# A hybrid streaming encoder block on eight cores: attention slots of two key tiles regrouped into slots of three

## The diff under test

A slot now holds three key tiles: scores and exp are 1,536 columns wide, there are 704 slots and four buffers of a_pT. The PSUM has 8 banks, and the two score tiles take six, so the V products have one bank and the products of S5 and the blocks have one, where each had two. The rates of `plan()` are 0.33 (S5), 0.58 (blocks) and 0.6 (transposes) a slot, where they were 0.22 and 0.36. During attention VectorE copies the gate products out of the bank and ScalarE takes tanh of two of them in one instruction; the sum of squares of a block's rows moves from ScalarE to VectorE during attention, and the root moves to GpSimd. The store of the transposed output moves to ScalarE's queue, and the reordering copy of y_b (`natural`) goes, with its reordering done in the last multiply of `zb`.

```diff
+RATE_5, RATE_B, RATE_T = 0.33, 0.58, 0.6
...
+TPS = 3
+NPT = 4
+DVE_OPS = {"h": 2, "T": 1, "t1": 1, "t2": 1, "x": 4, "arg": 4, "yo": 1, "cp": 1, "za": 2, "zb": 3, "ua": 1, "ub": 2, "o": 1, "sq": 1, "fin": 4}
...
-    W.NSLOT = len(tiles) // 2
+    W.NSLOT = len(tiles) // TPS
     W.first = [next(i for i, t in enumerate(tiles) if t[0] * 8 + t[1] == u) for u in range(64)]
     W.last = [W.first[u + 1] - 1 if u + 1 < 64 else len(tiles) - 1 for u in range(64)]
+    W.pv_at = {}
+    prev = 0
+    for u in range(64):
+        lo = prev + 1
+        for i in range(W.first[u], W.last[u] + 1):
+            prev = max(i // TPS + 1, lo)
+            W.pv_at.setdefault(prev, []).append(i)
...
+        dve.append((W.pv_at["end", u], 6, ("h", u // 8, u % 8)))
+    turned = [(W.pv_at["end", 8 * g + 7] + 2, [("T", g, 0), ("T", g, 1)]) for g in range(NCH)]
     due = {}
     W.units, W.bank, W.start, W.end = [], {}, {}, {}
     W.before = {}
-    W.mm_at = []
-    slot, credit = 4, 0.0
+    W.staged = {}
+    W.sq_dve = set()
+    slot, credit = 3, 0.0
     on_bank = [None] * 8
     n_mm = []
     pending = list(order)
 
     def rate(s, kind):
-        return (0.22 if kind in ("S", "W", "Y") else 0.36) if s <= W.NSLOT else 0.95
-
-    n = 0
+        return 0.95 if s > W.NSLOT else RATE_T if kind == "T" else RATE_5 if kind in ("S", "W", "Y") else RATE_B
...
-        bank = n % 2 if not late else min(range(8), key=lambda i: (due[on_bank[i]] if on_bank[i] else -1, i))
-        n += 1
+        bank = 0 if not late else min(range(8), key=lambda i: (due[on_bank[i]] if on_bank[i] else -1, i))
         ready = slot
         if on_bank[bank] is not None:
             ready = max(ready, due[on_bank[bank]])
             W.before[key] = on_bank[bank]
+        if kind in ("za", "zb", "glu", "ga", "gb"):
+            p = pair_of(key)[0]
+            if p not in W.staged:
+                W.staged[p] = slot < W.NSLOT - 12
...
-                due["x", key[1]] = e + 2
-                dve.append((e + 2, 2, ("x", key[1])))
+                due["x", key[1]] = e + 1
+                dve.append((e + 1, 2, ("x", key[1])))
         elif kind == "Y":
             due[key] = e + 1
-            dve.append((e + 1, 2, ("arg", key[1])))
-            act.append((e + 4, 0, ("s5", key[1])))
-            dve.append((e + 7, 0, ("yo", key[1])))
+            dve.append((e + 1, 0, ("arg", key[1])))
+            act.append((e + 3, 0, ("s5", key[1])))
+            dve.append((e + 5, 0, ("yo", key[1])))
...
+        elif staged:
+            due[key] = e + 1
+            dve.append((e + 1, 0, ("cp",) + key))
+            if kind == "za" and key[2] % 2 or kind in ("zb", "gb"):
+                act.append((e + 1, 1, ("tp", pair_of(key)[0])))
+            if kind == "za" and key[2] % 2:
+                dve.append((e + 3, 3, ("za", key[1], key[2] - 1)))
+                dve.append((e + 3, 3, key))
+            if kind == "zb":
+                dve.append((e + 3, 3, key))
+                if key[2] == 3:
+                    due["zbe", key[1]] = e + 4
...
+                if e < W.NSLOT - 3:
+                    W.sq_dve.add(key[1:3])
+                    dve.append((e + 1, 4, ("sq", key[1], key[2])))
+                else:
...
-        pT = [sb(f"a_pT{i}", [128, 1024], BF16) for i in range(3)]
+        pT = [sb(f"a_pT{i}", [128, TPS * 512], BF16) for i in range(NPT)]
...
-        S = [ps(f"a_S{i}", [128, 1024]) for i in range(2)]
-        O = [ps(f"a_O{i}", [128, 512]) for i in range(2)]
-        PD = [ps(f"z_pf{i}", [128, 512]) for i in range(2)]
-        banks = [PD[0][:], PD[1][:], S[0][:, 0:512], S[0][:, 512:1024], S[1][:, 0:512], S[1][:, 512:1024], O[0][:], O[1][:]]
+        S = [ps(f"a_S{i}", [128, TPS * 512]) for i in range(2)]
+        O = ps("a_O", [128, 512])
+        PD = ps("z_pf", [128, 512])
+        banks = [PD[:]] + [S[i][:, j * 512:(j + 1) * 512] for i in range(2) for j in range(TPS)] + [O[:]]
...
+            def root(b):
+                if (b, 3) in W.sq_dve:
+                    pool.wait_ge(s_dve, dn["sq", b, 3])
+                else:
+                    pool.wait_ge(s_act, an["sq", b, 3])
+                if (b, 0) in W.sq_dve:
+                    pool.wait_ge(s_dve, dn["sq", b, 0])
+                if b >= 2:
+                    pool.wait_ge(s_dve, dn["fin", b - 2])
+                pool.tensor_scalar(out=rstd[b % 2][:], in0=ss2[b % 2][:], scalar1=1.0 / D, scalar2=EPS, op0=ALU.mult, op1=ALU.add).then_inc(s_ms, 1)
+                pool.wait_ge(s_ms, b + 1)
+                pool.tensor_tensor(out=rstd[b % 2][:], in0=rstd[b % 2][:], in1=mhalf[:], op=ALU.pow).then_inc(s_rs, 1)
...
+            def outputs(i_t):
+                a, part = divmod(i_t, TPS)
+                g, h, pieces = tiles[i_t]
+                u = g * 8 + h
+                c = min((i_t - first[u]) // 8, NCH - 1 - g)
+                v_t = Vc[chunk_at[g, h, c] % NKV]
+                new = i_t == first[u]
+                if part == 0 or new:
+                    pe.wait_ge(s_exp, a + 1)
+                if new and u >= 1:
+                    pe.wait_ge(s_dve, dn["h", (u - 1) // 8, (u - 1) % 8])
+                o3 = O[:, 0:260].rearrange("p (t e) -> p t e", t=4)
+                for j, (kt, i0, nq, off, _) in enumerate(pieces):
+                    for t in range(nq):
+                        ends = i_t == last[u] and j == len(pieces) - 1 and t == nq - 1
+                        c0 = part * 512 + off + t * 128
+                        mm = pe.matmul(o3[:, i0 + t, :], lhsT=pT[a % NPT][:, c0:c0 + 128], rhs=v_t[:, kt - 8 * c, :], start=new, stop=ends)
+                        new = False
+                mm.then_inc(s_pv, 1)
...
+                    if ("cp",) + old in dn:
+                        pe.wait_ge(s_dve, dn[("cp",) + old])
...
+                if kind == "tp":
+                    n = key[1]
+                    b, i = divmod(n, 14)
+                    second = ("za", b, 2 * i + 1) if i < 2 else ("zb", b, i - 2) if i < 6 else ("gb", b, i - 6)
+                    act.wait_ge(s_dve, dn[("cp",) + second])
+                    th_free(n)
+                    return act.activation(out=th[n % 2][:], in_=tm[n % 2][:], func=AF.Tanh, scale=0.5)
...
+                    if a >= NPT:
+                        act.wait_ge(s_pv, TPS * (a - NPT + 1))
+                    act.activation(out=pT[a % NPT][:], in_=S[a % 2][:], func=AF.Exp).then_inc(s_exp, 1)
...
+            def staged(key):
+                dve.wait_ge(s_pf, pf[key])
                 settled(0)
-                for fc in range(4):
-                    v.inc(dve.tensor_copy(out=ybN[:, fc, :].rearrange("p (n j) -> p j n", j=8), in_=ybP[:, fc]))
+                p, t_ = banks[W.bank[key]], tm_of(key)
+                if key[0] == "glu":
+                    v.inc(dve.tensor_scalar(out=t_, in0=p, scalar1=0.5, scalar2=half[:, key[2]:key[2] + 1], op0=ALU.mult, op1=ALU.add))
+                else:
+                    v.inc(dve.tensor_copy(out=t_, in_=p))
```

More of the change, by code:

```diff
@@ L27 @@
 TPI = 6.283
+RATE_5, RATE_B, RATE_T = 0.33, 0.58, 0.6
+FILL_FIRST = False
 class Ctx:
@@ L1111, in attn_tiles, with pair_of, pair_end @@
     return tiles
-DVE_OPS = {"h": 2, "T": 1, "t1": 1, "t2": 1, "x": 4, "arg": 4, "yo": 1, "nat": 4, "za": 2, "zb": 3, "ua": 1, "ub": 2, "o": 1, "fin": 5}
+TPS = 3
+NPT = 4
+DVE_OPS = {"h": 2, "T": 1, "t1": 1, "t2": 1, "x": 4, "arg": 4, "yo": 1, "cp": 1, "za": 2, "zb": 3, "ua": 1, "ub": 2, "o": 1, "sq": 1, "fin": 4}
+def pair_of(key):
+    kind, b, fc = key
+    if kind == "za":
+        return 14 * b + fc // 2, fc % 2
+    if kind in ("glu", "zb"):
+        return 14 * b + 2 + fc, 0 if kind == "glu" else 1
+    return 14 * b + 6 + fc, 0 if kind in ("ga", "ua") else 1
+def pair_end(n):
+    b, i = divmod(n, 14)
+    return ("za", b, 2 * i + 1) if i < 2 else ("zb", b, i - 2) if i < 6 else ("ub", b, i - 6)
 def plan():
@@ L1191, in plan @@
         for i in range(count):
-            if kind == "Y" and i == 3 and due["x", key[1]] + 3 > slot:
-                slot, credit = due["x", key[1]] + 3, 0.0
+            if kind == "Y" and i == 3 and due["x", key[1]] + 2 > slot:
+                slot, credit = due["x", key[1]] + 2, 0.0
             while credit < cost:
                 slot += 1
-                credit = min(credit + rate(slot, kind), 1.2)
+                credit = min(credit + rate(slot, kind), 1.3)
             credit -= cost
@@ L1208, in plan @@
         on_bank[bank] = key
+        staged = kind in ("za", "zb", "glu", "ga", "gb") and W.staged[pair_of(key)[0]]
         if kind in ("S", "W"):
@@ L1251, in plan @@
     W.end_slot = max(dve[-1][0], act[-1][0], len(n_mm)) + 1
+    W.store_at = {W.end["T", o, 1] + 2: o for o in range(NCH)}
     W.dve_at = [[k for s, _, k in dve if s == a] for a in range(W.end_slot + 1)]
@@ L1301, in stage2 @@
         merged = sb("z_mg", [128, 8, 512], BF16)
-        thb = [sb(f"z_th{i}", [128, 512], BF16) for i in range(4)]
-        tmp = [sb(f"z_t{i}", [128, 512]) for i in range(4)]
```

(97 more changed lines are left out.)

103 lines of the change are left out of this document (43 added, 60 removed).

## The computation

```python
h = rmsnorm(x, g_norm[l]) * (1.0 + scale[:, None, :]) + shift[:, None, :]
proj = h @ w_in[l]
q, k, v, f_logit, z_a, u, z_b, g_a, g_b = jnp.split(proj, offsets, axis=-1)
y_a = forgetting_attention(q, k, v, log_f)            # causal softmax(q k / 8 + F_t - F_s) v
y_a = y_a.reshape(Bsz, S, FOX_WIDTH) * jax.nn.silu(z_a)
y_b = s5_ssm(u, ...)                                  # complex diagonal states, Re(C x) + D u
y_b = jax.nn.gelu(y_b)
y_b = y_b * jax.nn.sigmoid(y_b @ w_glu[l] + b_glu[l])
y_b = y_b * jax.nn.silu(z_b)
merged = jax.nn.sigmoid(g_a) * (y_a @ w_up_a[l]) + jax.nn.sigmoid(g_b) * (y_b @ w_up_b[l])
x = x + gate[:, None, :] * (merged @ w_out[l])
return rmsnorm(x, g_final)
```

## The kernel as it stood

| | |
|---|---|
| time, median of 3 runs | 2163.88 us (2159.43 to 2232.65) |
| span of the profiled core 5 | 2211.0 us (the profiled cores: 2147.0 to 2211.0) |
| die 0, median span and granted TensorE clock | 2156.7 us, 0.970 |
| die 1, median span and granted TensorE clock | 2199.2 us, 0.940 |
| busy: TensorE, ScalarE, VectorE, GpSimd | 92%, 69%, 48%, 17% |

### Its profile

How to read it: one execution, slowest core, us unless ns; L and a number is a source line. 1 busy time by engine, 2 the same in 40 slices (tenths; PEclk the granted TensorE clock), 3 DMA queues, 4 the chain that set the end, 5 groups by cost and what they waited for, 6 DMA issues and landing times.

```text
span 2211.0 us, 50519 instructions; the slowest of 8 cores (2147.0 to 2211.0 us)
## 1 busy us (share of the span) xinstructions
PE 2029.0 (92%) x17458; PEld 1088.8 (49%) x17458; DVE 1052.3 (48%) x1889; ACT 1525.6 (69%) x1977; POOL 370.7 (17%) x455
## 2 busy tenths in 40 slices
PE   5899998888889989899999899989999899999997
PEld 1455444443445555555555555555565454444442
DVE  5476777677646666563113211222123236446443
ACT  2455554566589999899999999998999853133231
POOL 2234334333123323221000100001000101011000
PEclk9899999999989999999999999999999899888887
DMA  9966696455758798655232424226232613031120
GB/s 245 205 177 183 181 279 196 116 181 158 205 159 212 194 208 211 186 157 150 69 94 75 124 72 134 77 78 180 76 92 81 188 59 93 22 115 56 60 76 39
DMA packets 157972, 301.93 MB, mean 137 GB/s; under 512 B 24744, under 2 KB 90696, under 8 KB 154504
## 3 DMA queue, kind: packets, MB, share of 16 engines
q0 software_dynamic: 52512, 156.43, 25.4%
q1 hardware_dynamic: 104352, 140.12, 22.6%
q10 hardware_dynamic: 864, 2.15, 0.3%
HBM read 227.12 MB, written 85.20 MB: 141 GB/s over the span
## 4 chain that ended last, share of the span: by engine, by line
PE 59%; ACT 6%; DMA 3%; issue 3%; DVE 1%; SPq 0%; POOL 0%; DVEq 0%; ACTq 0%; POOLq 0%
PE a_S L1488 20%; PE a_O L1511 9%; PE z_pf L1611 9%; PE a_S L1611 5%; ACT a_pT L1676 4%; PE z_pf L1597 3%; DMA a_V<-V_d 3%; PE z_pf L1582 3%; PE a_O L1611 2%; PE a_S L1597 2%; PE a_S L1582 2%; PE a_O L1597 1%; PE a_O L1582 1%; PE z_pf L1541 1%; PE a_S L1492 1%
## 5 line engine op out<-in xcount | busy, mean ns | idle before, releaser
L1676 ACT ACTIVATE a_pT<-a_S 128x1024 bf16<-128x1024 f32 x1056 | 1036.7, 1025 | 65.5 <-PE a_O L1511 22.3
L1488 PE MATMUL a_S<-a_Q,a_K 70*128 70x512 bf16 (+3 forms) x2304 | 648.5, 366 | 80.8 <-ACT a_pT L1676 41.3
L1511 PEld LDWEIGHTS a_O<-a_V,a_pT 128*128 128x128 bf16 x8448 | 398.0, 98 | 227.1 <-issue 16.1
L1511 PE MATMUL a_O<-a_V,a_pT 128*128 128x65 bf16 x8448 | 435.4, 194 | 0.2 <-ACT a_pT L1676 0.2
L1488 PEld LDWEIGHTS a_S<-a_Q,a_K 70*128 70x128 bf16 x2304 | 192.5, 98 | 289.8 <-issue 204.4
L1449 POOL DMA_DIRECT2D out<-z_x x28 | 15.0, 536 | 873.4 <-DVE z_x L1808 872.5
L659 PE MATMUL p_pf<-p_hT,wu 128*128 128x512 bf16 x512 | 127.6, 406 | 27.0 <-DVE p_Q L818 13.9
L1785 DVE SCALAR_TENSOR_TENSOR z_t<-z_th,z_pf 128x512 f32<-128x512 bf16 x70 | 48.1, 687 | 186.2 <-PE z_pf L1597 185.6
L482 POOL TENSOR_SCALAR p_hn<-p_x,p_rstd 128x1024 bf16<-128x1024 f32 x32 | 102.8, 3213 | 195.0 <-DVE p_rstd L834 194.6
L1693 DVE RECIPROCAL a_rec<-a_O 128x4 f32<-128x4 f32 x64 | 11.8, 185 | 244.5 <-PE a_O L1511 244.5
L633 PE MATMUL p_pf<-wv,p_hT 128*128 128x512 bf16 x512 | 123.6, 385 | 4.6 <-DVE p_V L817 2.4
(11 more groups left out here) (338 smaller groups left out, 3109.3 us busy)
## 6 DMA issues: line engine op xcount, KB each, us to landing
a_K<-K_d SPq DMA_DIRECT2D x288, 140.0 KB
a_V<-V_d SPq DMA_DIRECT2D x288, 130.0 KB
p_x<-x POOLq DMA_DIRECT2D x56, 512.0 KB, 6.4
z_x<-x POOLq DMA_DIRECT2D x32, 512.0 KB, 10.7
out<-z_x POOLq DMA_DIRECT2D x32, 512.0 KB, 3.7
M_d<-s_M SPq DMA_DIRECT2D x32, 320.0 KB, 4.3
z_mg<-M_d POOLq DMA_DIRECT2D x32, 320.0 KB, 4.5
V_d<-p_V POOLq DMA_DIRECT2D x16, 520.0 KB, 8.2
```

Of the source, the lines that this page charges most:

```text
L1488: mm = pe.matmul(S[a % 2][:, c0:c0 + nq * 128], lhsT=k_t[:, k0:k0 + 128], rhs=q_t[:, i0 * 128:(i0 + nq) * 128], start=(j == 0), stop=(not ...
L1511: mm = pe.matmul(o3[:, i0 + t, :], lhsT=pT[a % 3][:, c0:c0 + 128], rhs=v_t[:, kt - 8 * c, :], start=new, stop=ends)
L1676: act.activation(out=pT[a % 3][:], in_=S[a % 2][:], func=AF.Exp).then_inc(s_exp, 1)
```

## Measured

New time over old: 1.0348, so slower.

The changed kernel is slower: 1.0348 times the time before, 95% interval 1.0311 to 1.0385. Its median is 2,234.5 us (2,230.2 to 2,243.4), and the kernel before lies near 2,160 us. In some executions the cores of one die, or of both, show a lower granted clock and take longer, and the ratios and run times from here on are of executions without that. The profile is of core 3, span 2,229.0 us.

What follows compares the result with a forecast made beforehand. It took ScalarE and TensorE as nearly full during attention, with TensorE alone behind it. 165 us more behind attention less 90 us of attention made 75 us more, about 2,237 us; it predicted 2,235 us, between 2,150 and 2,300 us.

Steps and rivals of the forecast that it cites:

- this trade: Whole kernel: cheaper ScalarE shortens attention by 90 us, but less work placed there adds 165 us behind it.
- Slower, by about 75 us: Whole kernel: 75 us more, about 2,237 us; chance of slower by over 2% put at 0.70.
- 165 us more behind attention: Behind attention: some 620 more products run on TensorE there and cost 165 us.
- the price of a product behind attention: Behind attention: 1,604 remaining products took 426 us before, so 0.266 us each.
- Attention 90 us shorter: Attention: 704 slots of 1.525 us take about 1,074 us in place of some 1,165 us.
- The exp of 1,536 columns: ScalarE in attention: one takes 1.456 us; 704 take 1,025 us where 1,056 shorter ones took 1,083 us.
- The 0.07 us a slot for everything else: Attention: 0.07 us a slot for the rest, with tanh pairs and with squares and roots gone.
- What goes in: Attention slots: about 315 left for blocks hold 460 products, where 1,084 went in before.
- The lost slot of the single bank: Blocks in attention: each unit waits for its copy and loses a slot; a block of 336 takes some 230 slots.
- the fixed S5 slots: S5 in attention: 11 slots a group before and after, so 352 slots, half of attention after the change.
- The way to the other side: Whole kernel: attention 1,040 us, longer tail 490 us at 0.22 us a product, about 2,100 us; faster by over 2% 0.13.

Runs made afterwards that it cites:

- Placing 1,803 products: The changed kernel without the lost slot, with rates raised to 0.44 for S5 and 0.66 for the blocks; ratio 1.0258 to the kernel before.

## Review

### Why the prediction's sum came out near, and which of its steps failed

**The main cause of the loss.** The change widens the slot from two key tiles to three, and the plan lays work by the slot: 11 slots for each of the 32 S5 groups in both kernels, and about 1.4 block products a slot where it was 1.6. There are 704 slots in place of 1,056. So the plan places 1,085 products beside attention in place of 1,704, TensorE is less busy there (88% against 91% beside S5, 92% against 96% beside the blocks), and 2,211 products in place of 1,592 run behind attention. On the median core attention, from the start of its first exp to the end of its last, became 80 us shorter (1,176 to 1,096 us) and the part behind it 144 us longer (360 to 504 us). The whole is 1.0348 times the time before. The prediction named this trade and its sign. The kernel before, with only its block rate lowered so that it places 1,325 products, takes 1.0214 times its time, so placing less costs by itself.

Seen from TensorE, which does the same products in both kernels: over attention and the rest it is busy for 1,446 us before and 1,462 us after, and idle for 88 and 140 us (medians of the cores). The loss is mostly idle time. The 88 us were also about all that a cheaper ScalarE could have won.

**Slower, by about 75 us.** Forecast was 2,235 us from 2,164; the ratio of 1.0348 on about 2,160 us is 75 us. The prediction's sum was 165 us more behind attention less 90 us of attention (75 us on 2,164 are 2,239; it wrote about 2,237 and forecast 2,235). Measured are 144 and 80, both smaller, with opposite signs: 64 us. The other 11 us are not in the sum. They lie between one execution's median core and the slowest core over all runs; the profiled execution of the changed kernel was its fastest, at 2,230 us. That 75 met 75 is in part luck.

**The step that failed: the price of a product behind attention.** The prediction took 0.266 us, from the slowest core of the profile before. That core ran this part at a granted clock of 0.84, 0.80 from 1,900 us on; core 3 had 0.99 and took 360 us, 0.226 us each. These lines are of the kernel before on core 5, around the end of attention (ScalarE's exps) and behind it (all engines); the clock follows the counts:

```profile
1794.00:1800.00 6.00, 0.29 (x1) 1.00 0.04 14
```

```profile
1900.00:2211.00 311.00, 295.56 (x1126) 122.06 (x1123) 150.33 (x207) 79.95 (x131) 24.10 (x40) 0.80 0.18 61
```

The second stretch holds 1,126 recorded matmuls in 311 us; on core 3 it was 1,601 in 360 us. By the first, attention ended there at 1,794 us and not near 1,785 us as the prediction read it, which put 9 us of attention into this price as well.

At 0.226 the 620 further products are 140 us, not 165; measured were 144. The clocks of all cores were to be had before: the term should have come from a core without the lower clock. The Trainium skill, "TensorE: Matmul & The Clock Gate", section "Wait — 56ns, not 53.3ns?", gives 215.7 ns from start to start of matmuls of 512 columns at the full clock. The 0.225 to 0.230 us a product in every run's rest is 4 to 7% above it, with TensorE's idle time in it, 5% of the rest in both kernels.

**Attention 90 us shorter: 80 measured.** This term was too large as well. The exp of 1,536 columns, put at 1.456 us from the two shorter forms, took 1.461 us. The Trainium skill, "ScalarE: Activation LUTs", section "Step-by-step: what each stage is for", gives 0.833 ns an element whatever the function; the trace has (1,461 - 1,026) / 512 = 0.85 ns, 2% more, and agrees. The 0.07 us a slot for everything else was too low: 1,096 us in 704 slots are 1.557 us a slot, 0.096 above the exp. Attention came to 22 us more than the 1,074 us forecast; that it shows as 10 us only is because attention before was 1,176 us and not some 1,165.

On core 3 TensorE waited longer for the V tiles (30 us against 11) and, newly, 17 us for the one V bank, and ScalarE waited for TensorE. Part of the overrun goes with TensorE's clock, which the prediction did not consider. Beside S5 the mean granted clock was 0.98 to 0.99 on cores 0 to 3 before; in the changed kernel it was 0.93 to 0.97, and a core with a lower one got through fewer slots. Cores 4 and 5 of the changed kernel, all engines (TensorE first, ScalarE fourth, then the clock):

```profile
640.00:1150.00 510.00, 452.16 (x5548) 288.03 (x5547) 227.19 (x363) 464.10 (x360) 104.24 (x160) 0.93 0.61 157
640.00:1150.00 510.00, 450.75 (x5767) 289.46 (x5766) 235.95 (x377) 481.01 (x374) 103.28 (x159) 0.97 0.62 161
```

TensorE is as long busy on both, but core 4 got 5,548 matmuls done in that time against 5,767, and ScalarE 14 exps fewer, which are some 21 us. All eight cores line up this way. An estimate from these two rows is that the lower clock, 0.95 to 0.96 on the median core, made 15 to 20 of the 22 us. All 63 falls of the clock beside S5 in the changed kernel come at a TensorE wait of more than 1 us, 38 of them at the new wait for the V bank; the kernel before had 13 falls there.

**What goes in.** Forecast were 460 block products in attention; 488 went in. The forecast 2,225 products behind it are 2,211 by the plan.

**The lost slot of the single bank.** The prediction gave this, beside the fixed S5 slots, as the reason for the small number. That a unit loses a slot is right: with the unit allowed to start in the slot in which its bank comes free, 306 more products went in and the two comparable runs took 2,188 and 2,210 us, where the changed kernel took 2,230 to 2,243 us. But the bank is not the only lever. With only the S5 rate raised from 0.33 to 0.44 and the lost slot kept, 146 more went in, attention grew by 2 us, and the ratio fell to 1.0207. With only the block rate raised, to 0.88, 303 more went in, attention grew by 60 us, the rest shrank by 65 us, and the ratio was 1.0315. So a product costs about 0.01 us where S5 leaves TensorE idle (2 us for all 146, less than the cores differ by), 0.20 us beside the blocks when it is packed with three others into a slot while 133 slots stay empty, and 0.23 us behind attention. Idle time that can be used cheaply lies in the S5 half of attention. There the plan spreads the same 32 groups over 362 slots of three tiles, where it was 359 of two: 1,086 key tiles in place of 718, half as much again.

**The way to the other side.** The prediction's chance of a faster kernel rested on attention at little more than the exps, 1,040 us, and the rest near the full clock at 0.22 us a product. The clock part came true (0.99 granted, 0.228 us), but it was true of the cores without the lower clock before as well, so it brought nothing; and attention took 1,096 us.

**What stays open.** No kernel with three-tile slots reached the kernel before: the nearest are the one without the lost slot (2,188 and 2,210 us) and the one with the S5 rate at 0.44 (1.0207). So a better plan wins back some 1.4 of the 3.5%, and the rest stays with the wide slot. Placing 1,803 products, more than the 1,704 of the kernel before, cost 0.28 us each for the last 412 inside attention and gave 1.0258. In that run TensorE was 95% busy beside the blocks, but 82% beside S5, where core 3 waited 29 us for S5 products to be read out of their one bank and 7 us for the V bank. What a second bank for either would bring was not tried, since PSUM has none left. The Trainium skill, "PSUM — Partial Sum Buffer", section "Specifications (TRN2)", gives 8 banks of 512 fp32 values a partition; the allocation here agrees: six for two score tiles of 1,536 columns, one for V, one for the rest. On two-tile slots, all products on one bank, 1,303 placed, took 1.0375, and two banks with 1,325 placed took 1.0214; but the first plan also fills its slots less evenly (142 beside the blocks empty, 258 with two, against one in nearly each), so the price of the one bank by itself is not shown.

### What to carry to other kernels

When background work is planned by the slot, a wider slot needs more of it in each: count what is placed in all, and price what falls out by the part where it lands. Then ask in which stretch the engine is idle. Some 300 more products brought the changed kernel from 2,230 to 2,243 us down to 2,188 and 2,210 us when they filled empty slots, and only to 2,220 to 2,236 us when they were packed into slots beside the blocks that were already in use. Before making one engine cheaper, look how much idle time the other one has. Take unit prices from a core at the clock that the runs compared will have.

### What was not expected of the hardware

In the changed kernel TensorE's clock falls from its full level (2.4 GHz, granted 1.00) to its lower one (1.2 GHz, granted 0.50) for some microseconds again and again beside S5, while TensorE is 88% busy there on average. This is one such stretch on core 4, with what lay before and behind it:

```profile
768.00:772.00 4.00, 2.33 (x28) 1.20 (x25) 2.60 (x5) 4.00 (x4) 2.87 (x5) 1.00 0.67 168
772.00:789.00 17.00, 16.38 (x125) 9.96 (x126) 5.24 (x8) 9.56 (x8) 1.09 (x2) 0.50 0.51 117
789.00:806.00 17.00, 15.80 (x216) 10.35 (x213) 7.30 (x11) 16.84 (x14) 3.21 (x5) 1.00 0.50 131
```

Around the fall TensorE waited 2.0 us for the V bank (start, duration, and in brackets its idle time before and what ended it):

```profile
772.62 1.04 PE L1576 MATMUL a_O<-a_V,a_pT 128*128 128x65 bf16 x16 [2.00 <-DVE a_yq L1767]
```

In 17 us at the lower level ScalarE got through 8 exps, in the next 17 us at the full level through 14. The mean of 0.93 on this core means some 70 of 510 us at the lower level, where core 3 of the kernel before, at 0.99, had about 10 us in 360. From 640 to 1160 us the eight cores have 63 such falls, and every one comes during or just behind a wait of TensorE of more than 1 us: 38 times for the V bank, 25 times for a V tile. The kernel before had 13 falls from 640 to 1000 us, 11 of them at a wait for a V tile and none at one for a V bank. 26 of the 89 such waits of the changed kernel had no fall. So the single V bank may cost more than its 17 us of waiting; a kernel without these waits was not run, and the tie is one in time only.

The part behind attention is 40% longer in the changed kernel and just as dense, but it ran at a granted clock of 0.99 on every core, where the profile before had two cores at 0.84 in it. The cost of one product there is the same within 3% in all eight kernels (0.225 to 0.230 us), so here it can be taken as a fixed price on cores without the lower clock.
